# Attention probabilities turned by DMA transposes instead of TensorE

### Which function is being tuned?

```python
# q (B,S,16,64), k/v (B,S,2,64); blocks of 128 queries see 256 keys, the window is 128
scores = einsum('bnqhgd,bnshd->bnhgqs', qb, k_ext) * scale
scores = where(band & has_prev, scores, -inf)
probs = softmax(concatenate([scores, sink], -1), -1)[..., :-1]
out = einsum('bnhgqs,bnshd->bnqhgd', probs, v_ext)
attn = out * silu(g_attn)
```

### What does the change do?

The four transposes of a unit leave TensorE. SP issues four DMA transposes (`turn`), SBUF to SBUF, 128x128 bf16 each, from P into PTc. PTc has three buffers, PTp one. `split` masks PTc into PTp and then PTc in place. V's product and the gating of a unit come one step later (s-4, were s-3), and `split` too (s-3, was s-2), so the pipeline has 36 steps, not 35. The rows of P are 144 elements apart, not 132. The transposes of units 27 to 31 are put between SP's loads of the output stage.

```diff
-STEP_POS += [(OUT0 + k, 15) for k in range(7)]
+STEP_POS += [(OUT0 + k, 15) for k in range(8)]
...
-    P = own("P", [3, 4, 132], BF16)
-    PTc = own("PTc", [2, 4, 128], BF16)
-    PTp = own("PTp", [2, 4, 128], BF16)
+    P = own("P", [3, 4, 144], BF16)
+    PTc = own("PTc", [3, 4, 128], BF16)
+    PTp = own("PTp", [4, 128], BF16)
...
+            def turn(i):
+
+                e.wait_ge(act_n, 4 * i + 4)
+                if i >= 3:
+                    e.wait_ge(pe_PV, i - 2)
+                for k in range(4):
+                    e.dma_start(out=PTc[:, i % 3, k], in_=P[:, i % 3, k, 0:128], transpose=True).then_inc(d_pt[i % 3], 16)
+
+            for i in range(27):
+                turn(i)
             e.wait_ge(pe_g, done(OUT0 - 1))
             for b in range(NB):
                 if b >= 3:
                     e.wait_ge(d_od[b % 3], 16 * (b // 3))
                 if b == 2:
+                    turn(27)
+                    turn(28)
                     e.wait_ge(d_ring[0], tile_at["w3"][1])
                 e.dma_start(out=xd[b % 3], in_=x_d[sl(b + 1), :]).then_inc(d_xd[b % 3], 16)
                 if b == 2:
                     e.dma_start(out=fg_bc, in_=fg_d.partition_broadcast(128)).then_inc(d_fg, 16)
+                    for i in range(29, NU):
+                        turn(i)
...
                 if i >= 3:
-                    e.wait_ge(pe_T, i - 2)
+                    e.wait_ge(d_pt[i % 3], 64 * (i // 3))
                     e.wait_ge(dve_rd, i - 2)
...
             def split(i):
-                e.wait_ge(pe_T, i + 1)
-                if i >= 2:
-                    e.wait_ge(pe_PV, i - 1)
-                tt(PTc[:, i % 2], PT, mjc_b, ALU.mult).then_inc(dve_pt, 1)
-                tt(PTp[:, i % 2], PT, mjp_b, ALU.mult).then_inc(dve_pt, 1)
+                e.wait_ge(d_pt[i % 3], 64 * (i // 3 + 1))
+                if i >= 1:
+                    e.wait_ge(pe_PV, i)
+                tt(PTp, PTc[:, i % 3], mjp_b, ALU.mult).then_inc(dve_pt, 1)
+                e.wait_ge(dve_pt, 2 * i + 1)
+                tt(PTc[:, i % 3], PTc[:, i % 3], mjc_b, ALU.mult).then_inc(dve_pt, 1)
...
-                if 0 <= s - 3:
-                    gated(s - 3)
-                if 0 <= s - 2 < NU:
-                    split(s - 2)
+                if 0 <= s - 4:
+                    gated(s - 4)
+                if 0 <= s - 3 < NU:
+                    split(s - 3)
...
-            def turn(i):
-                e.wait_ge(act_n, 4 * i + 4)
-                if i >= 1:
-                    e.wait_ge(dve_pt, 2 * i)
-                for k in range(4):
-                    t = e.transpose(out=PT[:, k, :], in_=P[:, i % 3, k, 0:128], identity=ident)
-                t.then_inc(pe_T, 1)
-
...
             def attend(s):
-                if 0 <= s - 3:
-                    values(s - 3)
-                if 0 <= s - 2 < NU:
-                    turn(s - 2)
+                if 0 <= s - 4:
+                    values(s - 4)
                 if s < NU:
                     scores(s)
```

More of the change, by code:

```diff
@@ L211, in build_nc @@
     SC = pp[2][:, :].rearrange("p (h k) -> p h k", h=4)
-    PT = bank(6).bitcast(BF16)[:, 0:512].rearrange("p (h q) -> p h q", h=4)
     PV = bank(7, 0, 256)
@@ L219, in sem @@
         return nc.alloc_semaphore(name)
+    d_pt = [sem("d_pt%d" % i) for i in range(3)]
     d_c, d_cst, d_w, d_hp, d_gb, d_fg = sem("d_c"), sem("d_cst"), sem("d_w"), sem("d_hp"), sem("d_gb"), sem("d_fg")
@@ L226, in build_nc @@
     pe_su, pe_xt, pe_ada, pe_mt, pe_g = sem("pe_setup"), sem("pe_xt"), sem("pe_ada"), sem("pe_modt"), sem("pe_group")
-    pe_S, pe_T, pe_PV, pe_mix, pe_sel, pe_o = sem("pe_scores"), sem("pe_ptrans"), sem("pe_pv"), sem("pe_mix"), sem("pe_gatesel"), sem("pe_out")
+    pe_S, pe_PV, pe_mix, pe_sel, pe_o = sem("pe_scores"), sem("pe_pv"), sem("pe_mix"), sem("pe_gatesel"), sem("pe_out")
     act_gr, act_h = sem("act_gaterow"), sem("act_h")
@@ L996, in values @@
                     e.wait_ge(dve_at, i)
-                for kb, src in ((0, PTp), (1, PTc)):
+                for kb, src in ((0, PTp), (1, PTc[:, i % 3])):
                     for r in range(2):
                         m = mm(PV[64 * r:64 * r + 64, :], V[:, n + kb, 64 * g:64 * g + 64],
-                               src[:, i % 2, 2 * r:2 * r + 2].rearrange("p a b -> p (a b)"), kb == 0, kb == 1)
+                               src[:, 2 * r:2 * r + 2].rearrange("p a b -> p (a b)"), kb == 0, kb == 1)
                 m.then_inc(pe_PV, 1)
             def attend(s):
-                if 0 <= s - 3:
-                    values(s - 3)
-                if 0 <= s - 2 < NU:
-                    turn(s - 2)
+                if 0 <= s - 4:
+                    values(s - 4)
                 if s < NU:
```

### Where does the old version spend its time?

One profiled execution on the slowest core, in us unless ns is written; L12 is line 12 of the kernel. 1 busy time (PEld: TensorE's weight loads), 2 busy tenths in 40 slices (PEclk: granted clock), 3 DMA queues, 4 the chain that ended last, 5 costly groups with the idle time before them and its releaser, 6 DMA issues.

```text
span 573.8 us, 9102 instructions; the slowest of 8 cores (566.3 to 573.8 us)
## 1 busy us (share of the span) xinstructions
PE 508.2 (89%) x2954; PEld 238.9 (42%) x2954; DVE 275.9 (48%) x521; ACT 190.2 (33%) x539; POOL 135.0 (24%) x151
## 2 busy tenths in 40 slices
PE   0335798897999999999999999999999999999992
PEld 0333533333444447544444444444444444444441
DVE  2334303454400004745455466567777846755553
ACT  1456451102011003346553343445556254122221
POOL 5121500000000002200100221220002544577672
PEclk9999698898999999999999999999999999999997
DMA  8999999999991899999999469299951960554313
GB/s 235 237 251 236 163 155 159 155 159 157 162 151 24 119 132 149 199 156 161 152 166 158 53 105 142 25 150 166 162 88 35 213 194 2 219 220 148 147 74 146
DMA packets 61712, 85.05 MB, mean 148 GB/s; under 512 B 1418, under 2 KB 57826, under 8 KB 58340
## 3 DMA queue, kind: packets, MB, share of 16 engines
q0 software_dynamic: 55872, 55.58, 69.9%
q1 hardware_dynamic: 4612, 28.33, 13.9%
q10 hardware_dynamic: 1184, 0.57, 0.5%
HBM read 131.66 MB, written 8.39 MB: 244 GB/s over the span
## 4 chain that ended last, share of the span: by engine, by line
PE 69%; DVE 10%; DMA 8%; issue 5%; ACT 4%; POOL 2%; DVEq 1%; ACTq 1%; POOLq 0%; SPq 0%
PE pp L865 67%; DMA qT<-sgu_w 6%; DMA aT<-x 2%; ACT sb_P L565 2%; DVE tnha L616 2%; PE pp L988 1%; DVE aT L616 1%; DVE pp L738 1%; DVE sb_nmax L746 1%; POOL hTa L466 1%; POOL aT L440 1%; DVE hTa L616 1%; DVE sb_lnst L811 1%; ACT tnha L586 1%; DVE mrow L616 1%
## 5 line engine op out<-in xcount | busy, mean ns | idle before, releaser
L865 PE MATMUL pp<-hTa,ring 128*128 128x512 bf16 x768 | 180.5, 391 | 7.8 <-DVE hTa L613 4.3
L865 PEld LDWEIGHTS pp<-hTa,ring 128*128 128x128 bf16 x768 | 74.9, 100 | 106.4 <-issue 34.4
L865 PE MATMUL pp<-ring,aT 128*128 128x512 bf16 x512 | 113.3, 379 | 1.9 <-DVE mrow L616 1.3
L865 PEld LDWEIGHTS pp<-ring,aT 128*128 128x128 bf16 x512 | 49.1, 98 | 60.6 <-issue 4.2
L556 ACT ACTIVATE sb_P<-sb_P,sb_rden 128x128 bf16<-128x128 bf16 x128 | 40.9, 390 | 93.2 <-DVE sb_rden L753 93.2
L865 PE MATMUL pp<-ring,hTa 128*128 128x512 bf16 x256 | 57.6, 379 | 0.0
L565 ACT ACTIVATE sb_P<-pp,sb_nmax 128x129 bf16<-128x129 f32 x128 | 45.5, 370 | 29.8 <-DVE sb_nmax L746 29.8
L466 POOL TENSOR_TENSOR hTa<-hTa 128x512 f32<-128x512 f32 x31 | 51.0, 1662 | 12.9 <-DMA hTa<-x 7.5
L601 ACT ACTIVATE cacta<-hTa 128x512 bf16<-128x512 f32 x32 | 20.2, 631 | 63.9 <-POOL hTa L466 61.5
L865 PEld LDWEIGHTS pp<-ring,hTa 128*128 128x128 bf16 x256 | 24.2, 98 | 31.6 <-issue 4.5
L913 PE MATMUL pp<-sb_ident,aT 128*128 128x128 bf16 x144 | 15.5, 293 | 20.9 <-DVE aT L613 19.7
(11 more groups left out here) (137 smaller groups left out, 540.9 us busy)
## 6 DMA issues: line engine op xcount, KB each, us to landing
ring<-w_ada POOLq DMA_DIRECT2D x9, 2048.0 KB, 41.5
ring<-w_in POOLq DMA_DIRECT2D x5, 2048.0 KB, 46.8
aT<-x SPq DMA_DIRECT2D x9, 1024.0 KB, 10.9
ring<-w_out POOLq DMA_DIRECT2D x4, 2048.0 KB, 23.4
hTa<-x SPq DMA_DIRECT2D x8, 1024.0 KB, 5.0
y<-hTa SPq DMA_DIRECT2D x7, 1024.0 KB, 4.5
ring<-w_in POOLq DMA_DIRECT2D x12, 512.0 KB, 43.0
vn<-w_ada POOLq DMA_DIRECT2D x3, 2048.0 KB, 43.2
```

The lines of the kernel that those rows point to most:

```text
L865: return e.matmul(out, lhsT=lhs, rhs=rhs, start=start, stop=stop)
```

### How long did it take before?

| what | before |
| --- | --- |
| time, median of 3 runs | 576.97 us (574.51 to 577.51) |
| profiled execution, time | 575.57 us |
| its span on the slowest core | 573.8 us (566.3 to 573.8 us over the cores) |
| TensorE busy | 508.2 us (89%) |
| VectorE busy | 275.9 us (48%) |
| ScalarE busy | 190.2 us (33%) |
| GpSimd busy | 135.0 us (24%) |
| share of the 16 DMA engines, GpSimd's queue | 69.9% |
| share of the 16 DMA engines, SP's queue | 13.9% |
| TensorE on the chain that ended last | 69% |
| mean granted TensorE clock, slowest core | 0.973 |

### What was predicted before the run?

The prediction took TensorE to bound the kernel where the change acts; 577.0 us less 10.6 us for the removed transposes gave 566.4 us. It predicted 567 us, 8 times in 10 between 562 and 597 us.

### What happened to the run time?

Slower: a run takes 0.59% more time than it did.

The kernel became slower by 0.6%: 578.82 us (median of 12 runs) beside 574.78 us for the kernel before on the same chips, ratio 1.0059 with a 95% interval of 1.0038 to 1.0079. Of each kernel's twelve runs one disturbed run (615.33 us, 658.69 us) is left out of the ratio. The three runs of the kernel before that the prediction had (576.97 us) lay 2 us above the larger sample.

A forecast was written before the change was run, and what follows sets the result against it.

The forecast's parts named there:

- 32 x 0.33 = 10.6 us, all on the path: Attention steps: taking four transposes off TensorE shortens each of 32 steps by 0.33 us, 10.6 us in all.
- read SBUF now and may get shorter: VectorE's two mask multiplications per attention step: reading SBUF might shorten them; counted as nothing.
- The rival that I priced: SP's queue: transposes one after another, 1.8 us each, 7.2 us per step, near 597 us; slower by over 0.5%: 0.37.

### Why was the prediction wrong?

I forecast 567 us, faster by 10.6 us; the kernel came out 0.6% slower (578.8 us beside 574.8 us), that is 3.4 us by the ratio. Between the forecast change and the measured one lie some 14 us. Three parts make up most of them: a cost that the forecast did not have, a gain that was half as large, and a term put at nothing.

**The main cause of the slower time: SP issued the output stage's loads late.** The prediction looked at the transfers' landing and their rate; it did not look at what else SP issues. The changed kernel's SP spends 1.2 us on each transposing transfer, and the order of its program puts the transposes of attention unit 26 ahead of the first two loads of x for the residual, and those of units 27 and 28 ahead of the third, each set behind a wait for ScalarE. On the slowest core the first loads left 7.3 us after the output projection began, where they had left 0.2 us after it, and the output stage grew from 122.3 to 127.4 us (mean of the cores). With those loads alone put on ScalarE's queue, and all 128 transposing transfers kept, the kernel took 574.6 us, 0.9989 of before; with late loads alone put into the kernel before, it took 582.8 us, 1.0131 of before. GpSimd is the link: it waits for x, then comes late to the gating branch's product that TensorE needs. TensorE waited 0.6 to 3.7 us for it, depending on the core, and 0.2 us on every core once the loads left on time. Behind TensorE's waits in the output stage the granted clock fell, on six of the eight cores and on none before: on one of them 24 matmuls behind a wait of 3.14 us took 7.03 us, where 24 take 5.34 us.

**The step "32 x 0.33 = 10.6 us, all on the path" was wrong by half.** It took 0.33 us for TensorE's transposes off each of 32 attention steps. The 0.33 us is right: the trace after shows the scores directly behind V's product. That TensorE is the only bound was read from its busy time, 25.00 of 25 us, and from waits of at most 1.3 us. Both describe the pace at which it ran, not how close the next engine is. With TensorE's transposes left out of the kernel before for all units but the first, and the waits that hung on them, the ratio was 0.9910 (0.9880 to 0.9939): 5.2 us. In the stage of the gates, where two attention steps come close together and VectorE also applies the gates, 11 steps gave 0.5 us and not 3.6 us, and TensorE waited three times, 2.2 us in all, for VectorE's masked probabilities.

**The step that VectorE's two mask multiplications "read SBUF now and may get shorter", counted as nothing, was wrong in its sign.** Their median stayed (0.41 us before, 0.42 and 0.43 us after), and where GpSimd works on SBUF in the same moment they take up to 1.68 us. With the changed kernel's order but nothing transposed by any engine, it took 0.9962 of before with the masks' source in SBUF and 0.9885 with it in PSUM, where only the first unit's transposes stood on TensorE besides; the output stage was 124.3 us and 121.9 us. Some 1.5 us of these 2.4 us is TensorE's clock, which fell behind its longer waits for VectorE. In the sums from the first scores on the source costs 2.9 us, of the 5.0 us that the removal is worth. The Trainium skill, in "SBUF — State Buffer", section "SBUF: two separate sides", describes this: a VectorE operation with two SBUF inputs and a GpSimd operation that reads SBUF exclude each other for a whole instruction. The trace agrees: the 1.68 us multiplication ended 0.29 us after GpSimd's product of 1.90 us, and one with an input in PSUM ran through it in 0.41 us.

**The rival that I priced did not happen.** The way to a slower kernel was seen, but not the one that it took. I had feared transfers served one after another at 1.8 us, 7.2 us a set, and 597 us. SP needs 4.8 us for a set, less than the 6.0 us of a close step, and the landing of 6.5 us fits into the two steps that a set has. VectorE waited only 4.0 us in all for PTc. That 578.8 us lies between 562 and 597 us is therefore luck: the upper part of that range stood for this queue, which did not build up. ScalarE, whose next exponentials need the P buffer that a transfer is still reading, waited 7.7 us, but it has time to spare: the first stretch of the attention lost 0.4 us to the transfers (54.3 us, and 53.9 us with nothing transposed). The Trainium skill gives 1,309 ns for a 128x128 bf16 transpose by DMA ("VectorE: DVE Perf Modes", section "The three transpose paths"); here the issue alone took 1.2 us and the landing 2.2 us at the least and 6.5 us in the median, beside the weight loads.

**A smaller part: the weights.** On some cores the weights of a row of gates came late to TensorE. On one it waited 1.9 us for them, and the eight matmuls behind the wait took 3.59 us, where eight take 1.90 us; the granted clock of the window from 350 to 375 us was 0.93, a part of it at the lower of the two levels, after that idle time. Five of the eight cores had such a wait, and their stage of the gating branch's v took 69.0 to 72.5 us; the three without it took 68.4 us. In the kernel before no core waits for them. With nothing transposed three cores waited, at most 0.9 us, and the stage took 68.4 us as a mean; with plain copies all eight waited, 0.3 to 2.3 us, and it took 69.2 us; with the transposing transfers it took 69.6 us. So the transfers bring these waits, transposing or not. That they do it by filling the DMA engines (share 1.26 from 250 to 275 us, was 1.15) is likely and not shown.

The parts add up, as means over the cores from the first scores to the end (one execution of each kernel): leaving out the transposes on TensorE is worth 5.0 us, reading SBUF takes 2.9 us, the transfers and the late loads 4.4 us, and the change ends 2.4 us longer (sums before rounding). The time of the slowest core grew by 3.4 us (1.0059 x 574.8), as the cores also spread apart: the output stage took 124.4 to 129.6 us, where all had 122.1 to 122.4 us. With the loads' place changed alone the sum fell by 4.6 us, 4.0 us of them in the output stage, to that of the kernel with nothing transposed (326.6 and 326.7 us). Beside that kernel it is 1.4 us longer up to the output stage and 1.6 us shorter from there on. Whether the transfers themselves still cost the slowest core anything is open: the ratios are 0.9989 (0.9970 to 1.0009) and 0.9962 (0.9943 to 0.9982).

### What carries over to other kernels?

Before you move work to a queue, read what else its engine issues, and in what order: an issue of 1.2 us behind a wait delays every load that stands behind it in the program, and the engine that pays can be one that the change never touched. An engine at 100% with no waits tells that it sets the pace now, not that the pace follows it down: look for the next chain in each stage, and price a removal by leaving the work out once. An operand that moves from PSUM to SBUF can lose its independence of GpSimd, even where the operation's median duration stays the same. And a new wait of TensorE can cost more than its length: here its clock fell behind some of them, so look at the granted clock before you price one.

### What did the runs show of the hardware?

- VectorE's tensor_tensor with both inputs in SBUF (128x512 bf16) took 0.42 us alone and up to 1.68 us beside a GpSimd tensor_tensor of 1.90 us on SBUF; with one input in PSUM it kept to 0.41 us beside it.
- A transposing transfer of 128x128 bf16, SBUF to SBUF, held SP for 1.2 us (a plain copy of the same size 0.59 us) and made 160 packets. Beside the weight loads both landed after about the same time, 6.5 us and 7.0 us.
- TensorE's granted clock was 1.00 on all cores from the first scores to the end of the output projection in the kernel before. After a wait of 3.14 us on core 1 of the changed kernel it was 0.66 in the next 5 us, and 24 matmuls took 7.03 us; after one of 2.24 us on core 7 it stayed at 1.00, and 24 took 5.34 us.
